# A two-layer trunk step: output products and norms of the later tiles on VectorE instead of GpSimd, another order of the gathered rows, and a fourth weight block loaded ahead

## The diff under test

GpSimd only sends gathers now. VectorE makes the three later output products' gating and addition (`added_later`) and the norm of tiles 1 and 2, after the permuted numbers of tile 0 are out; ScalarE no longer scales those tiles, and takes their squares later. TensorE transposes tiles 1 and 2 after the last scores of tile 0. The places of the gathered rows come in another order. In the second layer the conditioning vector isn't loaded and put through Silu again, and four modulation blocks are loaded ahead instead of three, the fourth into the place beside the ring; the small tiles of the first norm move to make room for it.

```diff
-OUT_ON_DVE = [(0, 0), (1, 0), (0, 1)]
-OUT_ON_POOL = [(1, 1), (0, 2), (1, 2)]
+OUT_FIRST = [(0, 0), (1, 0), (0, 1)]
+OUT_LATER = [(1, 1), (0, 2), (1, 2)]
...
     yield "PQ0", 2
-    yield "N2", 1
     yield "PS", 2
     yield "PERM", 0
     for u in range(4):
         yield "SPREAD", u
     yield "PQ0", 3
     yield "PS", 3
+    yield "N2", 1
     yield "N2", 2
...
-ROUTE_INVERSE = 12
-
-ROW_OF = [0, 1, ROW_G, ROW_E, ROW_S, 2, 3, 4, 5, ROW_C] * 2 + [0, 1, ROW_G, ROW_E]
-ROW_OF += [ROW_S, 2, 3, 4, 5, ROW_C, 0, 1, ROW_G, ROW_S, 2, 3]
-ROW_OF += [4, 5, ROW_C, 0, 1, ROW_G, 6, 7, 2, 3, 4, 5]
+
+ROW_OF = [0, 1, ROW_E, ROW_S, 2, 3, 4, 5, ROW_C, ROW_G] * 2 + [0, 1, ROW_E, ROW_S]
+ROW_OF += [2, 3, 4, 5, ROW_C, ROW_G, 0, 1, ROW_S, 2, 3, 4]
+ROW_OF += [5, ROW_C, ROW_G, 0, 1, 6, 7, 2, 3, 4, 5, ROW_C]
 while len(ROW_OF) < T * SLOTS:
-    ROW_OF += [ROW_C, 0, 1, 2, 3, 8, 9, 6, 7, 4, 5]
-ROW_OF = ROW_OF[:T * SLOTS - 6] + [2, 3, ROW_C, 0, 1, 4]
...
-AHEAD = 3
+AHEAD = RING + 1
...
-        return (RING if n == self.extra else self.turn(n) % RING) * CHUNK
+        beside = n == self.extra or (self.layer and n == RING)
+        return (RING if beside else self.turn(n) % RING) * CHUNK
...
-            sp.dma_start(K.cT.rearrange("p a b -> p (a b)"), io["c_rows"]).then_inc(S["ctx_loads"], 16)
             if l:
                 K.loaded = AHEAD
             else:
+                sp.dma_start(K.cT.rearrange("p a b -> p (a b)"), io["c_rows"]).then_inc(S["c_landed"], 16)
                 K.load_weights(sp, l, 1)
                 sp.dma_start(K.x[:, :, :], io["x"].rearrange("(t p) n -> p t n", p=P)).then_inc(K.start, 16)
                 sp.dma_start(K.C[:, :], io["consts"]).then_inc(K.consts, 16)
@@ -663,8 +663,9 @@
 
         @block.scalar
         def _(act):
-            act.wait_ge(S["ctx_loads"], 16)
-            nc.scalar.activation(K.cT, K.cT, ACT.Silu).then_inc(S["silu_c"], 1)
+            if l == 0:
+                act.wait_ge(S["c_landed"], 16)
+                nc.scalar.activation(K.cT, K.cT, ACT.Silu).then_inc(S["silu_c"], 1)
...
-            def apply(t):
-                pool.wait_ge(S["x_scaled"], t)
-                nc.gpsimd.tensor_tensor(K.h2(t), K.h2(t), mrow[:, 1, :], ALU.mult).then_inc(S["h_gained"], 1)
-                pool.wait_ge(S["h_gained"], t)
-                nc.gpsimd.tensor_tensor(K.h2(t), K.h2(t), srow[:, 1, :], ALU.add).then_inc(S["h_pool"], 1)
-
-            pool.wait_ge(S["masks"], 6)
-            pool.wait_ge(S["loads3"], 16)
-            pool.wait_ge(S["norm_rows"], 32)
-            for i, (h, t) in enumerate(OUT_ON_POOL):
-                if i == 2:
-                    apply(1)
-                K.wait_taken(pool, ("out", h, t))
-                nc.gpsimd.tensor_tensor(sent[:, i % 2, :], sent[:, i % 2, :], gt[:, 1, h * 512:(h + 1) * 512],
-                                        ALU.mult).then_inc(S["x_gated"], 1)
-                pool.wait_ge(S["x_gated"], i + 1)
-                xv = K.x[:, t, h * 512:(h + 1) * 512]
-                nc.gpsimd.tensor_tensor(xv, xv, sent[:, i % 2, :], ALU.add).then_inc(S["x_pool"], 1)
-            pool.wait_ge(S["x_pool"], 3)
+            K.wait_taken(pool, ("out", *OUT_LATER[-1]))
             pool.wait_ge(S["x_added"], 3)
             for t in range(T):
                 for n in range(SLOTS):
@@ -1966,14 +1949,16 @@
                     own = t * SLOTS + n
                     k = ROW_OF[own]
                     old = use_before(own)
-                    if own == 5:
-                        apply(2)
+                    if old is None and k == ROW_G:
+                        pool.wait_ge(S["x_added"], 6)
                     if old is None and k == ROW_C:
                         K.wait_full(pool, ("ps", 0, 3))
                     if old is None and 2 <= k < 6:
                         K.wait_full(pool, ("pq0", 1))
                     if old is None and 6 <= k < 10:
                         K.wait_full(pool, ("pq", 4 * (k // 2 - 3) + 3))
+                    if k == ROW_E and t == T - 1:
+                        K.wait_full(pool, ("ps", T - 1, 3))
...
             def take_out(i):
-                K.wait_full(act, ("out", *OUT_ON_POOL[i]))
-                if i >= 2:
-                    act.wait_ge(S["x_pool"], i - 1)
-                K.took(nc.scalar.copy(sent[:, i % 2, :], K.bank(("out", *OUT_ON_POOL[i]))[:, :]), ("out", *OUT_ON_POOL[i]))
+                K.wait_full(act, ("out", *OUT_LATER[i]))
+                K.took(nc.scalar.copy(sent[:, i, :], K.bank(("out", *OUT_LATER[i]))[:, :]), ("out", *OUT_LATER[i]))
 
             def deviation(t):
                 act.wait_ge(S["stats_sq"], 6 + t)
-                nc.scalar.activation(sqt, K.x[:, t, :], ACT.Square, accum_out=st[:, 32 + t:33 + t]).then_inc(S["stats_sq"], 1)
+                nc.scalar.activation(K.h2(t), K.x[:, t, :], ACT.Square, accum_out=st[:, 32 + t:33 + t]).then_inc(S["stats_sq"], 1)
                 act.wait_ge(S["stats_sq"], 7 + t)
                 nc.scalar.activation(st[:, 35 + t:36 + t], st[:, 32 + t:33 + t], ACT.Sqrt, scale=1.0 / D, bias=K.eps)\
                     .then_inc(S["stats_sqrt"], 1)
-
-            def scaled(t):
-                act.wait_ge(S["rstd_ready"], t + 1)
-                nc.scalar.activation(K.h2(t), K.x[:, t, :], ACT.Copy, scale=st[:, 35 + t:36 + t]).then_inc(S["x_scaled"], 1)
 
             def soft(t, i):
                 act.wait_ge(S["soft_in"], 2 * t + (2 if i is None else i + 1))
@@ -2018,7 +1997,7 @@
                 if n_use == 0:
                     act.wait_ge(S["h_ready"], T + 1)
                 if n_use == 4:
-                    act.wait_ge(S["h_pool"], 2)
+                    act.wait_ge(S["h_ready"], 2 * T)
                 place, old = spread_places()[n_use]
                 if old:
                     act.wait_ge(S["dot_done"], old)
@@ -2034,32 +2013,27 @@
             take_scores(0, 0)
             take_queries(1)
             take_scores(0, 1)
-            take_out(0)
-            act.wait_ge(S["x_added"], 3)
-            act.wait_ge(S["x_pool"], 1)
+            for i in range(3):
+                take_out(i)
+            soft(0, 0)
+            take_queries(2)
+            take_scores(0, 2)
+            act.wait_ge(S["x_added"], 4)
             deviation(1)
-            take_out(1)
-            scaled(1)
-            take_out(2)
-            soft(0, 0)
-            act.wait_ge(S["x_pool"], 3)
+            take_spread(0, 0)
+            act.wait_ge(S["x_added"], 6)
             deviation(2)
-            take_queries(2)
-            norm2_act_take(K, act, (1,))
-            act.wait_ge(S["stats_sq"], 9)
-            take_scores(0, 2)
-            scaled(2)
-            for u in range(4):
+            for u in range(1, 4):
                 take_spread(0, u)
             take_queries(3)
             take_scores(0, 3)
-            norm2_act_take(K, act, (2,))
+            norm2_act_take(K, act, (1, 2))
...
-            for h, t in OUT_ON_POOL:
+            for h, t in OUT_LATER:
                 out(h, t)
             K.wait_weights(pe, ("big", W_PQ + 2))
             K.wait_bank(pe, ("pq0", 2))
             queries(2, (0, 1, 2, 3))
-            pe.wait_ge(S["h_pool"], 1)
-            norm2_pe(K, pe, 1)
             K.wait_taken(pe, ("pq0", 2))
             scores(0, 2)
             permute(0, 0)
@@ -2166,8 +2138,9 @@
             queries(3, (0, 1, 2, 3))
             K.wait_taken(pe, ("pq0", 3))
             scores(0, 3)
-            pe.wait_ge(S["h_pool"], 2)
-            norm2_pe(K, pe, 2)
+            for t in (1, 2):
+                pe.wait_ge(S["h_ready"], T + t + 1)
+                norm2_pe(K, pe, t)
...
+            def added_later(i):
+                h, t = OUT_LATER[i]
+                K.wait_taken(dve, ("out", h, t))
+                k = steps(nc.vector.tensor_tensor(sent[:, i, :], sent[:, i, :], gt[:, 1, h * 512:(h + 1) * 512], ALU.mult))
+                dve.wait_ge(S["dve_step"], k)
+                xv = K.x[:, t, h * 512:(h + 1) * 512]
+                nc.vector.tensor_tensor(xv, xv, sent[:, i, :], ALU.add).then_inc(S["x_added"], 1)
+
             def inverse(t):
                 dve.wait_ge(S["stats_sqrt"], 3 + t)
                 r = st[:, 35 + t:36 + t]
                 nc.vector.reciprocal(r, r).then_inc(S["rstd_ready"], 1)
+                dve.wait_ge(S["rstd_ready"], 1 + t)
 
             def top16(src, vals, idx, ms):
                 for m in ms:
@@ -2350,15 +2332,17 @@
             added(1)
             dve.wait_ge(S["norm_rows"], 32)
             inverse(0)
-            dve.wait_ge(S["rstd_ready"], 1)
             norm_apply_dve(K, dve, mrow, srow, (0,))
             added(2)
-            for n, _ in enumerate(route(0, (0,))):
-                if n == ROUTE_INVERSE:
-                    inverse(1)
+            for _ in route(0, (0,)):
+                pass
             gates(0, 0)
-            inverse(2)
             permuted(0, 0)
+            for i in range(3):
+                added_later(i)
+            for t in (1, 2):
```

(54 more changed lines are left out.)

## The program it belongs to

```python
sh1, sc1, gt1, sh2, sc2, gt2 = split(silu(c) @ w_mod + b_mod, 6)      # one set for context, one for latent
h = rmsnorm(x, g1) * (1 + sc1) + sh1                                  # start of a layer
...
x = x + gt1 * (merged @ w_out)                                        # output product
h2 = rmsnorm(x, g2) * (1 + sc2) + sh2                                 # second norm
q = h2 @ w_q                                                          # 8 heads, two halves each
s1, i1 = top_k(q1 @ keys1, 16); s2, i2 = top_k(q2 @ keys2, 16)
sc, ci = top_k(all sums s1 + s2, 16); e = i1[ci // 16] * 128 + i2[ci % 16]
act = gelu(sum(u[e] * h2)) * softmax(sc)
x = x + gt2 * sum(act * v[e])
```

## Where the time went without the edit

| | before |
|---|---|
| time, median of 3 runs | 3585.5 us (3581.26 to 3586.69) |
| profiled execution: time, span | 3589.23 us, 3587.4 us |
| busy: PE, DVE, ACT, POOL | 2739.4, 2087.4, 855.8, 1021.4 us |
| gathers on GpSimd (L1979) | 768, busy 879.4 us |
| gathers, share of 16 DMA engines' span | 54.4% (805.36 MB) |
| span by 40 slices: DMA tenths | 5222442349999999999932315323499999999997 |

### Profiler output for the unedited kernel

How to read it: one execution, slowest core, us unless ns; L and a number is a source line. 1 busy time by engine, 2 the same in 40 slices (tenths; PEclk the granted TensorE clock), 3 DMA queues, 4 the chain that set the end, 5 groups by cost and what they waited for, 6 DMA issues and landing times. The chain is left out here.

```text
span 3587.4 us, 41652 instructions
## 1 busy us (share of the span) xinstructions
PE 2739.4 (76%) x15518; PEld 1286.1 (36%) x15518; DVE 2087.4 (58%) x4837; ACT 855.8 (24%) x1946; POOL 1021.4 (28%) x888
## 2 busy tenths in 40 slices
PE   7999889999766555555589998999997665555554
PEld 4555655565312111111155456555652121111110
DVE  4966630167596676555459566311675967765554
ACT  1126630032222111111111266300322221111111
POOL 0000410034444444444200004000344444444442
PEclk9999999999888777777699999999998888778776
DMA  5222442349999999999932315323499999999997
GB/s 226 106 100 75 175 176 106 131 158 407 376 420 420 421 417 416 421 420 420 378 145 97 122 59 194 160 94 131 190 399 388 420 415 421 417 419 421 421 419 298
DMA packets 135210, 1022.30 MB, mean 285 GB/s; under 512 B 15440, under 2 KB 17168, under 8 KB 25436
## 3 DMA queue, kind: packets, MB, share of 16 engines
q0 software_dynamic: 110592, 805.36, 54.4%
q1 hardware_dynamic: 20544, 201.50, 14.6%
q10 hardware_dynamic: 3872, 12.78, 1.0%
HBM read 1015.49 MB, written 4.10 MB: 284 GB/s over the span
## 5 line engine op out<-in xcount | busy, mean ns | idle before, releaser
L2386 DVE CUSTOM_DVE_ANT_0 arena<-arena 128x1024 f32<-128x1024 f32 x768 | 933.7, 1236 | 535.0 <-DMA arena<-in_experts_dram,arena 532.0
L1979 POOL DMA_INDIRECT arena<-in_experts_dram,arena x768 | 879.4, 1145 | 1125.3 <-PE bank L2205 912.2
L2205 PE MATMUL bank<-arena 128*32 128x512 f32 x3072 | 584.6, 900 | 731.4 <-DVE arena L2398 731.4
L2028 ACT COPY arena<-bank 128x512 f32<-128x512 f32 x544 | 318.4, 586 | 923.0 <-PE bank L2129 868.5
L2205 PEld LDWEIGHTS bank<-arena 128*32 128x32 f32 x3072 | 102.7, 139 | 1097.1 <-DVE arena L2398 880.3
L2129 PE MATMUL bank<-hn,consts 128*32 128x512 f32 x2240 | 328.0, 714 | 0.0
L881 DVE SCALAR_TENSOR_TENSOR arena<-arena,vec 128x399 f32<-128x399 f32 (+1 forms) x576 | 315.3, 623 | 0.0
L985 PE MATMUL bank<-hT,arena 128*128 128x384 f32 x896 | 294.2, 492 | 10.0 <-PEq L646 10.0
L1667 PE MATMUL bank<-hT,arena 128*128 128x384 f32 x768 | 257.5, 489 | 0.0
L2129 PE MATMUL bank<-arena,consts 128*32 128x512 f32 x2112 | 252.6, 619 | 1.8 <-DVE arena L2341 1.8
L985 PEld LDWEIGHTS bank<-hT,arena 128*128 128x128 f32 x896 | 172.0, 192 | 130.0 <-issue 14.0
(11 more groups left out here) (272 smaller groups left out, 3015.2 us busy)
## 6 DMA issues: line engine op xcount, KB each, us to landing
arena<-in_w_big_dram SPq DMA_DIRECT2D x84, 2048.0 KB, 8.7
arena<-sums_scratch ACTq DMA_DIRECT2D x24, 512.0 KB, 4.4
arena<-in_experts_dram,arena POOLq DMA_INDIRECT x768, 15.0
arena<-mod_scratch SPq DMA_DIRECT2D x8, 1024.0 KB, 11.7
arena<-in_w_uq_dram SPq DMA_DIRECT2D x6, 768.0 KB, 4.6
arena<-in_w_ukv_dram SPq DMA_DIRECT2D x2, 1024.0 KB, 4.9
arena<-in_h0T_dram SPq DMA_DIRECT2D x2, 1024.0 KB, 5.5
out_new_state_dram<-arena SPq DMA_DIRECT2D x8, 256.0 KB, 3.2
```

What stands on the lines that cost most here:

```text
L1979: nc.gpsimd.indirect_dma_start(row(k), None, io["experts"], bass.IndirectOffsetOnAxis(ap=ei[:, t % 2, column(t, n):column(t, n) + 1], axis ...
L2028: K.took(nc.scalar.copy(spread_h[:, SPREAD_PLACES[place], c * 512:(c + 1) * 512], K.bank(name)[:, :]), name)
L2205: mm = nc.tensor.matmul(K.ps[ACC[c]][32 * a:32 * a + 32, :], Z[:, j % 2, a, 28 - 4 * r:60 - 4 * r], rw[:, D + c * 512:D + (c + 1) * 512], ...
L2386: nc.vector.tensor_tensor_reduce(out=U_rows, in0=U_rows, in1=spread_h[:, SPREAD_PLACES[spread_places()[n_use][0]], :], scale=1.0, scalar=0 ...
```

## Timing with the edit

New time over old: 0.9939, so faster.

The changed kernel takes 3567.22 us, median of 5 runs (3563.05 to 3569.23), against 3585.5 us for the kernel before (3581.26 to 3596.83); the ratio is 0.9939, with a 95% interval of 0.9926 to 0.9953. The predicted time was 3568 us. The ratio is not that of these two medians, which is 0.9949: the medians differ by 18.3 us, the ratio stands for 21.9 us (16.9 to 26.5). The profiled executions differ by 22.0 us in their spans (3587.4 and 3565.4 us), since that of the kernel before took 3589.23 us, 3.7 us more than its median.

A forecast was written before the change was run, and what follows sets the result against it. The prediction took gathers with full DMA engines to bound both expert stages. Start 5.6, last rows 8.8 and 1.7, and border 2.0 us sum to 18.1 us off 3585.5, so 3568 us, range 3559 to 3578.

The forecast's parts named there:

- the order: End of both expert stages: the last row reuses a place freed a batch sooner, 8.8 + 1.7 = 10.5 us.
- the last row: End of each expert stage: idle time before the last dot product falls by 8.8 us, then 1.7 us without competing loads.
- an earlier start: Start of each expert stage: an earlier permutation brings the first gather forward, 2.8 us per layer, 5.6 us in all.
- Contention goes: Before the routed numbers are ready: VectorE no longer works beside GpSimd's products, where a 64-element tensor_scalar takes 2.35 us.
- the permutation waits only for the scores: Start of each expert stage: the permutation, which waited 2.72 us for VectorE, follows TensorE's scores; 2.8 us per layer.
- The border: Between the layers: second-layer c load and Silu disappear and the fourth modulation chunk is resident, about 2.0 us.
- The strongest way to the other side: Expert stages: ScalarE's late spreads cost 5 us per layer, only the border's 2.0 us won, 3593.5 us; slower had chance 0.03.

## Review

### Why the prediction was right, and where its sum was not

The main cause of the measured gain is the new order of the gathered rows: it has no short reuse any more, that is no gather into a place that the batch just ahead of its own has read. With the two short reuses of the old order put back into the changed kernel, it took 3580.5 us against 3565.9 us, 14.6 us; the new order alone on the old kernel gave a ratio of 0.9963, 13.3 us (9.0 to 17.6). The prediction gave the order 10.5 us.

That the predicted time (3568 us) met the measured one (3567.2 us) within 1 us is partly luck. The predicted gain was 18.1 us and the medians differ by 18.3, but the ratio stands for 21.9 us (16.9 to 26.5), and when the same two kernels ran again they took 3592.1 and 3565.9 us. In the traces the sum has errors of both signs: a gain of 3 to 5 us per layer was not seen, the last row was taken 1.2 to 1.8 us too high in layer 1, and of the 5.6 us for an earlier start some 3 us show in the expert stages.

- *The last row is gathered after everything else, together with the loads of the next layer; 8.8 us and 1.7 us go.* Right in the mechanism. VectorE's idle time before the last dot product went from 10.09 to 3.11 us and from 2.96 to 1.24 us, so 7.0 and 1.7 us; in a second profile of the changed kernel layer 1 had 2.48 us left. The 1.2 to 1.8 us missing in layer 1 are the step that was mis-sized. The last gather was now sent at 1762.15 us, 9.5 us ahead of the loads (1771.66), and VectorE still waited longer for it than in layer 2, where there are none. The fourth block is not the reason, since the new order with three blocks had 2.49 us; that the loads are is argued and not shown. With the last gather made late again, in the otherwise changed kernel, the idle times were 9.02 and 2.79 us, the kernel took 3573.8 us, and the gather took 13.0 us to its dot product beside the loads and 5.8 us without them. The Trainium skill, "DMA: Bandwidth & Descriptors", section "Queues, rings and completion order", says that each DMA engine takes turns between the queues that have work for it. The trace agrees: sent 0.2 us behind the first of the loads, the row was in by 1782.56 us, while the loads kept the DMA engines full until 1790, so neither waited for the other's end.
- *What the prediction left out.* It looked at the order of the rows only at its end. In the old order gather 51 of a layer (counted from 0) too went into a place that the batch just before its own had read: GpSimd waited 8.55 us, the DMA share fell to 0.76 in that window (0.92 after), and what stood behind it was late, since the DMA engines are full from there on and little of the lost time is made up. By the two traces, dot product 60 gained 4.0 us in layer 1 and 5.4 us in layer 2, and dot product 200 still 3.1 and 5.5 us. With this one reuse put back into the changed kernel the wait was 7.55 us, the share 0.75, and the time 3574.2 us (ratio 0.9960 against 0.9939 and 0.9932).
- *Contention goes, the permutation waits only for the scores, the first gather comes 2.8 us sooner: 5.6 us in both layers.* The first steps are right: a tensor_scalar of 64 elements fell from 2.35 to 0.18 us, and the first gather is sent 73.5 us behind the first output product instead of 76.2. The Trainium skill, "SBUF — State Buffer", section "Who interferes with whom", says that VectorE and GpSimd share one pair of ports, and that where an instruction of VectorE needs it, the engine that issues first keeps it for its whole instruction while the other one blocks. The trace agrees: two short instructions of VectorE took 2.35 and 2.29 us beside GpSimd's of 2.35 us. The step that failed is the next, that an earlier first gather makes an earlier stage. The first batch's sum hangs on ScalarE's gelu, and that on a copy of queries at 801.67 us (801.96 before), so the first gather that waits for a batch was sent at 102.2 us behind the output products against 103.1, and gather 14 at 113.0 against 112.9. All the same, with GpSimd's products and norms moved to VectorE and the short reuses and the border left as they were (the exchange alone), the kernel won 6.1 us by time (2.9 to 9.3), close to the 5.6. Only 2.8 us of it show in the expert stages of the profiled runs, all but 0.2 of them in layer 2, and the new order with the old GpSimd work had its last dot products as early as the changed kernel (1071.9 and 1071.5 us against 1073.8 and 1070.9). So the size came out, but by luck as far as the traces show: the way there did not hold, and where the time goes is not settled.
- *The border: about 2.0 us.* Right against the old kernel: from the last dot product of layer 1 to the first product of layer 2's projection it took 34.5 us before and 32.4 us after. Against the new order it is worth more in the trace, because an earlier end of the layer runs into its own early loads: with the old border in the changed kernel, the small load of the conditioning vector was waited for 2.76 us instead of 0.25, and the way to the first modulation product took 13.9 instead of 9.6 us. By time the border was worth 1 to 4 us there (ratio 0.9942 against 0.9939 and 0.9932).
- *The strongest way to the other side, a first batch held back by 5 us per layer.* It did not happen. ScalarE took the first spread 2.8 us later (78.2 us behind the output products against 75.4), but the first batch's sum began at 99.3 us against 100.9, as the copy of queries ahead of the gelu set it in both kernels.

What stays open: about half of the exchange's 6.1 us (the interval alone leaves 3 us either way), and whether the border is worth 2 or 4 us of the kernel's time. One rival for the rest was not tested. The granted clock, averaged over all executions, was 0.874 to 0.877 in three rounds of the kernel before and 0.878 with the exchange alone, 0.877 in the changed kernel with the exchange taken back and 0.880 and 0.881 in the changed kernel. No experiment tells whether the exchange acts by way of the clock.

### What to carry to other kernels

For a ring of buffers behind a full DMA engine, list for every fill how many steps ago its buffer was last read, over the whole sequence and above all where one pattern passes into another and at the end; one distance of a single step cost 3 to 5 us here that the saturated stage hardly gave back. An operation that starts sooner is worth what the next join lets through: look up what ends the first wait behind it before the gain is booked. And what is made earlier at a border meets the traffic that was put there to be hidden, so that here even a load of 8 KB was waited for 2.5 us longer.

### What was not expected of the hardware

- The last dot products start well after the DMA engines have gone quiet. In the kernel before, the DMA share between 1770 and 1775 us was 0.30, with one gather still to be sent at 1773.98, and yet a dot product at 1775.68 was still counted as waiting for a gather that was sent by 1758.99; these dot products came 2.48 us apart to the end. Whether their data was in by then, the trace doesn't say. A gather sent into idle engines took 5.9 us to its dot product (3559.73 to 3565.60).
- Unchanged stages vary, and the granted clock varies with them. From the first modulation product after layer 2's attention projections began to the first product of its branch stage's norm, with the same instructions, the ten profiled runs took from 223.8 us (changed kernel with the short reuse at gather 51) to 231.0 us (kernel before). The changed kernel took 227.2 and 226.5 us, and 230.9 us with the exchange taken back; the exchange alone took 230.8 us. The mean granted clock of the stretch was 0.97 in the shortest, 0.95 to 0.96 in the six between 226.5 and 230.0 us, and 0.94 in the three longest; TensorE was busy for 205.4 us of the shortest and 211.2 us of the longest. The same stage of layer 1, ahead of both expert stages, took from 224.4 us at 0.97 to 230.4 us at 0.94. That alone makes two profiled spans differ by more than 5 us, and is why positions behind a common event were compared, not spans.
